# One layer of a hybrid encoder on one core: norm applied behind the projection, another order at the end of the output projection, gathers moved, the last expert by itself

## The chip, the core and the metric

The kernel runs on one core of a Trainium2 chip. A core has five engines with a queue each: TensorE (PE, matrix products into PSUM banks), VectorE (DVE), ScalarE (ACT), GpSimd (POOL) and SyncE (SP, which here only starts DMAs). They meet at semaphores only. PE loads the stationary operand of a product on its own track (PEld). The metric is the device time of one execution in microseconds; smaller is better.

## The reference

256 tokens (two tiles of 128, called t = 0 and t = 1) of width 2048, and 16 learned meta tokens in front of them, all float32:

```python
h = x + W_out @ [ RG_LRU(u) * gelu(yg) || diff_attention(q, k, v) ]   # u, yg, q, k, v = rmsnorm(h, norm1_g) @ W_in
xt = rmsnorm(h, norm2_g)
lg_g = xt @ rg_w + rg_b                       # 4 groups: the best one
lg_e = xt @ re_w + re_b                       # 4 experts in it: the best two, softmax of their logits
y = sum(gate[:, e] * ((silu(xt @ w_gate[e]) * (xt @ w_up[e])) @ w_down[e]) for e in range(16))
out = rmsnorm(h + y, final_g)
# rmsnorm(x, g) = x * rsqrt(mean(x * x) + 1e-6) * g
```

W_in is 2048 x 5120, W_out 2048 x 2048, and each of the 16 experts has three matrices of 2048 x 512 (4 MiB). The attention has 8 heads with two score maps each, the recurrent group 8 blocks of 128 channels. A norm is a factor of each token (1/rms) and a gain of each channel, so the factor may be applied to the products instead of to their input.

## The kernel before, in words

**Projection.** W_in comes in 40 chunks of 1 MiB, 24 for the heads (q, k and v of each) and 16 for the recurrent group, into a ring of three. ACT rounds a chunk to w_hi (L694), DVE takes the rest w_lo (L954). The activations are split in the same way into xt_hi (ACT, L701) and xt_lo (DVE, L966). PE adds three products of each: hi by hi (L1514), lo by hi (L1515), hi by lo (L1519). At the start x comes as two tiles; ACT squares each (L687), POOL raises the mean to the power -1/2 (L619), DVE multiplies (xn, L949), PE transposes xn (L1509), and only then are xt_hi and xt_lo made. Products leave PSUM by evictions on ACT, among them k_t, u_pad and yg_t. `keep_running(n)` is n products of a unit matrix that nobody reads (L1497), which fill PE's waits.

**Output projection.** W_out comes in 16 chunks q, four for each of four blocks of 512 columns. A chunk takes 16 products on w_hi (`by_hi`, L1689) and 8 on w_lo (`by_lo`, L1696), over both tiles. The accumulators of block b are two banks, `OUT_BANKS[b % 2]` = (5, 6) or (0, 1). When a block is done, DVE adds it to h_res (residual, L1159), PE transposes it (L1669) and, a chunk or two later, adds its part of the router's logits (L1675). ACT sums the squares and rounds h (hn_hi), DVE takes the rest (hn_lo, L1172).

**Routing.** Behind the last block come POOL's power (L670), the logits scaled by 1/rms plus bias (DVE, L1222), all pairs of logits compared by is_equal and is_gt (L1232 to L1238), the memberships, their prefix sums on PE (L1758), and the selection matrices (L1278).

**Experts.** The 16 experts are units k, four to a group g (a "quad"). A unit has twelve loads of 1 MiB: eight for the hidden part (gate and up, by pairs) and four for w_down. There are 14 slots and a few places more, which a fixed queue hands out; SyncE issues load n when PE has used what was in its slot (L519). PE does hidden products (L1810), transposes them (`turn`, L1820, which waits for ACT's copy gu_sb, L874), DVE makes h_f (L1336), PE does the down products (L1827), ACT and DVE split y in y_hi and y_lo, PE spreads it back to the tokens (`sums`, L1837) and DVE adds it to h_res (L1304). The inputs of the next quad are gathered by products with a selection matrix (L1783), eight gathers a quad; `next_gathers(k)` says which stand in unit k, the first two around `turn`, the others between the down products. `last_two` runs experts 14 and 15 (A and B) into each other: B's hidden part stands before A's down products, and B's down products come in eight half matrices (L1961) with sums of A and B between them. The final norm takes the first half of each token's square sum ahead of the second, and four stores of 0.5 MiB end the kernel.

## Time and profile before

| | us |
|---|---|
| median of 3 runs (lowest, highest) | 873.22 (872.91, 873.39) |
| profiled execution | 872.53 |
| its span, first to last instruction | 870.8 |
| PE busy (share of the span) | 832.9 (96%) |
| DVE, ACT, POOL busy | 412.5, 278.4, 45.0 |
| DMA | 266.42 MB, mean 306 GB/s |
| granted TensorE clock, mean | 0.992 |

The profile is of one execution, and times within it are from the span's start. Matmuls overlap, so that PE's busy time is not PE at its peak. A row of the timeline is one instruction or a run of like ones ("x8"); in brackets stands how long the engine had been idle before it and what released it. The granted clock is a share of 2.4 GHz. The DMA share is that of the core's 16 DMA engines.

### The profile page before, as it was taken

What the parts mean: (1) busy time and instruction counts of PE and PEld (TensorE: products, weight loads), DVE (VectorE), ACT (ScalarE), POOL (GpSimd) and SP (SyncE); (2) the same over time, 40 slices, a digit from 0 to 9 for tenths busy, and PEclk for the clock granted to TensorE, in tenths of its full rate; (3) what the DMA queues carried; (4) which work ended last, traced back from release to release, by engine and by line L of the source; (5) the groups of instructions that cost most, each with busy time, mean ns of one, the idle gap of its engine ahead of it and who ended that gap; (6) DMA issues with size and microseconds to landing.
All of it is one profiled execution on the core that took longest, in us unless ns stands there. A gap on an engine that the chain in (4) does not pass through costs nothing.

```text
span 870.8 us, 12296 instructions
## 1 busy us (share of the span) xinstructions
PE 832.9 (96%) x4941; PEld 548.3 (63%) x4941; DVE 412.5 (47%) x616; ACT 278.4 (32%) x451; POOL 45.0 (5%) x79
## 2 busy tenths in 40 slices
PE   7999999999999999999999999999999999888984
PEld 7999999999999988886433444434443444233331
DVE  6866666667787755557164133322233222321217
...
GB/s 257 143 150 144 145 145 144 146 153 203 164 178 178 118 289 345 235 252 395 399 382 392 421 421 420 422 422 420 421 421 421 421 421 421 422 422 421 421 413 129
DMA packets 127792, 266.42 MB, mean 306 GB/s; under 512 B 9618, under 2 KB 93683, under 8 KB 103411
## 3 DMA queue, kind: packets, MB, share of 16 engines
...
q8 instruction: 31, 0.51, 0.2%
...
q10 hardware_dynamic: 178, 0.05, 0.0%
...
## 4 chain that ended last, share of the span: by engine, by line
PE 72%; issue 11%; DMA 11%; DVE 4%; ACT 1%; POOL 0%; POOLq 0%; SPq 0%; DVEq 0%; ACTq 0%
PE ps L1810 21%; PE ps L1827 10%; PE ps L1514 9%; PE ps L1515 9%; PE ps L1519 9%; PE ps L1837 4%; DMA w_late<-in_exp_w_up 3%; DMA w_slot<-in_exp_w_down 3%; DMA w_slot<-in_exp_w_up 3%; PE ps L1783 2%; DMA raw<-in_w_in 1%; PE ps L1592 1%; PE ps L1570 1%; PE ps L1590 1%; DVE h_res L1317 1%
## 5 line engine op out<-in xcount | busy, mean ns | idle before, releaser
L1810 PE MATMUL ps<-w_slot,x_t 128*64 128x512 f32 x960 | 239.5, 600 | 7.3 <-DMA w_slot<-in_exp_w_up 6.2
L1514 PE MATMUL ps<-xt_hi,w_hi 128*128 128x272 f32 (+1 forms) x640 | 163.8, 291 | 2.5 <-DVE xt_lo L966 2.5
L1515 PE MATMUL ps<-xt_lo,w_hi 128*128 128x272 f32 (+1 forms) x640 | 160.4, 286 | 0.0
L1810 PEld LDWEIGHTS ps<-w_slot,x_t 128*64 128x64 f32 x960 | 75.6, 136 | 127.6 <-issue 126.8
L954 DVE TENSOR_TENSOR w_lo<-raw,w_hi 128x2048 fp32r<-128x2048 f32 x56 | 127.8, 2286 | 40.8 <-ACT w_hi L694 40.6
L1304 DVE SCALAR_TENSOR_TENSOR h_res<-ps,gates,h_res 128x1024 f32<-128x1024 f32 x60 | 76.8, 1283 | 127.8 <-PE ps L1837 127.8
L694 ACT ACTIVATE w_hi<-raw 128x2048 fp32r<-128x2048 f32 x56 | 107.1, 1915 | 91.2 <-DMA raw<-in_w_in 51.2
L1514 PEld LDWEIGHTS ps<-xt_hi,w_hi 128*128 128x128 f32 x640 | 121.0, 189 | 6.0 <-issue 5.6
L1515 PEld LDWEIGHTS ps<-xt_lo,w_hi 128*128 128x128 f32 x640 | 120.9, 189 | 0.3
L1827 PE MATMUL ps<-w_slot,h_f 128*64 128x512 f32 x424 | 96.2, 598 | 8.1 <-DVE h_f L1336 7.8
L1519 PE MATMUL ps<-xt_hi,w_lo 128*128 128x272 f32 (+1 forms) x640 | 87.8, 285 | 0.0
L874 ACT ACTIVATE gu_sb<-ps,tok 128x512 f32<-128x512 f32 x16 | 11.0, 688 | 237.5 <-PE ps L1810 237.5
L1519 PEld LDWEIGHTS ps<-xt_hi,w_lo 128*128 128x128 f32 x640 | 82.3, 189 | 0.0
L1827 PEld LDWEIGHTS ps<-w_slot,h_f 128*64 128x64 f32 x424 | 34.7, 136 | 58.5 <-issue 46.3
L1297 DVE TENSOR_TENSOR y_lo<-ps,y_hi 128x1024 fp32r<-128x1024 f32 x15 | 18.3, 1223 | 91.0 <-ACT y_hi L868 91.0
L1689 PE MATMUL ps<-w_hi,mix_hi 128*128 128x512 f32 x128 | 50.1, 392 | 0.0
L1689 PE MATMUL ps<-w_hi,mix_lo 128*128 128x512 f32 x128 | 49.9, 390 | 0.0
L868 ACT ACTIVATE y_hi<-ps 128x1024 fp32r<-128x1024 f32 x15 | 15.3, 1023 | 94.3 <-PE ps L1827 94.3
L1837 PEld LDWEIGHTS ps<-y_hi,back 64*128 64x128 f32 x120 | 11.2, 183 | 48.8 <-issue 24.3
L852 ACT ACTIVATE x_t<-ps,g2pc 128x256 f32<-128x256 f32 x64 | 25.5, 477 | 28.7 <-PE ps L1783 28.3
L1696 PE MATMUL ps<-w_lo,mix_hi 128*128 128x512 f32 x128 | 32.3, 393 | 0.0
L1837 PE MATMUL ps<-y_hi,back 64*128 64x512 f32 x120 | 29.8, 493 | 1.4 <-DVE h_res L1317 0.7
...
## 6 DMA issues: line engine op xcount, KB each, us to landing
...
```

The source lines that it names most:

```text
L694: eng.activation(w_hi[s][:, :, :], raw[s][:, :, :], ACT.Copy).then_inc(hi_ready, 1)
L852: eng.activation(x_row(g, kc), ps[:, (1, 7)[n % 2], j * QUAD * C:(j + 1) * QUAD * C].rearrange("p (u s) -> p u s", u=QUAD), ACT.Copy, scal ...
L954: eng.tensor_tensor(w_lo[s][:, :, :], raw[s][:, :, :], w_hi[s][:, :, :].bitcast(F32), ALU.subtract)\
L1304: return eng.scalar_tensor_tensor(out=h, in0=ps[:, bank:bank + 2, :], scalar=gates[:, t, ds(e, 1)], in1=h, op0=ALU.mult, op1=ALU.add).then ...
L1514: eng.matmul(o, w_hi[s][:, k, :], act_hi[:, k, t0:], start=(k == 0), stop=False, skip_group_check=True)
L1515: eng.matmul(o, w_hi[s][:, k, :], act_lo[:, k, t0:], start=False, stop=False, skip_group_check=True)
L1519: return eng.matmul(ps[:, acc, 0:act_hi.shape[2] - t0], w_lo[s][:, k, :], act_hi[:, k, t0:], start=False, stop=(k == KC - 1), skip_group_c ...
L1689: eng.matmul(ps[:, OUT_BANKS[b % 2][t], :], mix[:, c, t * P:(t + 1) * P], w, start=(j + cc + k == 0), stop=False, skip_group_check=True)
L1696: return eng.matmul(ps[:, OUT_BANKS[b % 2][t], :], mix_hi[:, c, t * P:(t + 1) * P], w, start=False, stop=(j == 3 and cc == 3), skip_group_ ...
L1810: ins = eng.matmul(ps[side * C:(side + 1) * C, bank, :], x(2 * j + c), w_slot[slots[side]][:, half, c * F:(c + 1) * F], start=(j + c == 0) ...
L1827: ins = eng.matmul(ps[side * C:(side + 1) * C, banks[b], :], h_f[:, f, :], w_slot[slot][:, b, side * F:(side + 1) * F], start=(f == 0), st ...
L1837: ins = eng.matmul(ps[:, bank + side, :], back[rows, t * P:(t + 1) * P], y[rows, i, :], start=(y is y_hi), stop=(y is y_lo))
```

## The change

**Front.** x comes as the first 1024 columns of both tiles, then chunk 0 of W_in, then two quarters. The gain of norm 1 and the meta tokens come on ACT's DMA queue. PE transposes x itself, without the norm, so that ACT's and DVE's splits don't wait for it. ACT takes the squares behind w_hi of chunks 1 and 2; POOL's power follows; DVE puts 1/rms on a diagonal, and PE spreads it in chunk 2 over all partitions (`spread_row`, then `rrow`). k_t, u_pad and yg_t are now evicted by DVE, times `rrow`; v is scaled at its transposition, and q by the scale of the softmax's input, which is now two instructions. `keep_running` is 8 + 6 + 6 instead of 24, and parts of a softplus stand later on DVE.

```diff
             eng = sp_e
-            eng.dma_start(metan[:, :], meta_tokens).then_inc(x_in[2], 16)
-            eng.dma_start(h_res[:, 0, :], x_rows[:, 0, :]).then_inc(x_in[0], 16)
-            eng.dma_start(h_res[:, 1, :], x_rows[:, 1, :]).then_inc(x_in[1], 16)
+            eng.dma_start(h_res[:, :, 0:D // 2], x_rows[:, :, 0:D // 2]).then_inc(x_in[0], 16)
...
+            load_qkv(0, 0)
+            for i in range(2):
+                cs = slice(D // 2 + i * D // 4, D // 2 + (i + 1) * D // 4)
+                eng.dma_start(h_res[:, :, cs], x_rows[:, :, cs]).then_inc(x_in[1 + i], 16)
...
+            eng.wait_ge(cols_ready, 1)
+            for c in range(KC // 2):
+                xt_high(c)
             hi(0, 0, 1)
...
+            for c in range(KC // 2, KC):
+                xt_high(c)
...
+            def spread_row():
+                eng.wait_ge(diag_ready, 1 + NT)
+                eng.matmul(ps[:, 7, 0:NM], ones[0:NM, :], at_m[:, 0:NM], start=True, stop=True, skip_group_check=True)
+                for t in range(NT):
+                    ins = eng.matmul(ps[:, 7, NM + t * P:NM + (t + 1) * P], ones[:, :], at_x[:, t, 0:P], start=True, stop=True,
+                                     skip_group_check=True)
+                ins.then_inc(row_spread, 1)
...
+            def k_out(h):
+                eng.wait_ge(chunk_done, 3 * h + 2)
+                eng.wait_ge(acc_out, 3 * h + 1)
+                eng.tensor_tensor(k_t[:, :], ps[:, 1, 0:T], rrow[:, :], ALU.mult).then_inc(acc_out, 1)
...
+                eng.tensor_tensor(u_pad[:, CONVW - 1:], ps[:, 0, 0:T], rrow[:, :], ALU.mult).then_inc(acc_out, 1)
...
+                eng.tensor_tensor(yg_t[:, b, :], ps[:, 1, 0:TX], rrow[:, NM:], ALU.mult).then_inc(acc_out, 1)
```

**Last block of the output projection.** Tile 0 keeps bank 0; tile 1 is accumulated in two halves of 256 columns in banks 1 and 6. In the block's first chunk all products of tile 0 stand first, then PE waits for the residuals of block 2. In the last two chunks everything of tile 0 comes before tile 1, and tile 1's last chunk goes half by half. SyncE gives the loads (7, 8, 9), (10, 11) and (14, 15, 16) free at the last three steps.

```diff
+        LAST_HALF = (1, 6)
...
-                    for t in range(NT):
+                    for t in range(1 if b == last and j == 0 else NT):
                         by_hi(q, cc, t)
+                if b == last and j == 0:
+                    eng.wait_ge(h_ready, NT * last)
+                    for cc in range(4):
+                        by_hi(q, cc, 1)
...
             q = N_OUT - 1
...
+            for i in range(2):
                 for cc in range(4):
-                    by_hi(q, cc, t)
...
+                    by_hi(q, cc, 1, (i,))
+                if i == 1:
+                    turn_half(0)
                 for cc in range(4):
-                    ins = by_lo(q, cc, t)
...
+                    ins = by_lo(q, cc, 1, (i,))
+                ins.then_inc(chunk_done if i else block_done, 1)
+                if i == 0:
+                    logits(last, 0)
```

PE before, first chunk (q = 12) of the last block; w_hi_57 and w_lo_56 are its two parts, tile 0 and tile 1 alternate in pairs:

```order
L1689 MATMUL ps<-w_hi_57,mix_hi 128x512
L1689 MATMUL ps<-w_hi_57,mix_lo 128x512
L1689 MATMUL ps<-w_hi_57,mix_hi 128x512
L1689 MATMUL ps<-w_hi_57,mix_lo 128x512
L1689 MATMUL ps<-w_hi_57,mix_hi 128x512
L1689 MATMUL ps<-w_hi_57,mix_lo 128x512
L1689 MATMUL ps<-w_hi_57,mix_hi 128x512
L1689 MATMUL ps<-w_hi_57,mix_lo 128x512
L1696 MATMUL ps<-w_lo_56,mix_hi 128x512 [waits lo_ready]
L1696 MATMUL ps<-w_lo_56,mix_hi 128x512 x7
```

PE after, in the same chunk, from the seventh product of tile 0; a name ending in 256 columns is tile 1:

```order
L1789 MATMUL ps<-w_hi_57,mix_hi 128x512
L1789 MATMUL ps<-w_hi_57,mix_lo 128x512
L1789 MATMUL ps<-w_hi_57,mix_hi 128x256 [waits h_ready]
L1789 MATMUL ps<-w_hi_57,mix_hi 128x256
L1789 MATMUL ps<-w_hi_57,mix_lo 128x256 x2
L1789 MATMUL ps<-w_hi_57,mix_hi 128x256 x2
L1789 MATMUL ps<-w_hi_57,mix_lo 128x256 x2
L1789 MATMUL ps<-w_hi_57,mix_hi 128x256 x2
L1789 MATMUL ps<-w_hi_57,mix_lo 128x256 x2
L1789 MATMUL ps<-w_hi_57,mix_hi 128x256 x2
L1789 MATMUL ps<-w_hi_57,mix_lo 128x256 x2
L1797 MATMUL ps<-w_lo_56,mix_hi 128x512 [waits lo_ready]
```

What was one run of sixteen products is now eight of tile 0, a wait for h_ready, and sixteen narrow ones of tile 1.

DVE before, from w_lo of chunk 12 (w_lo_56) to w_lo of chunk 14, with block 2's residuals:

```order
L954 TENSOR_TENSOR w_lo_56<-raw_55,w_hi_57 128x2048 [waits hi_ready]
L954 TENSOR_TENSOR w_lo_59<-raw_58,w_hi_60 128x2048 [waits hi_ready]
L1159 TENSOR_TENSOR h_res<-ps,h_res 128x512 [waits block_done]
L1159 TENSOR_TENSOR h_res<-ps,h_res 128x512 [waits chunk_done]
L954 TENSOR_TENSOR w_lo_62<-raw_61,w_hi_63 128x2048 [waits hi_ready]
```

After the change the same five stand there in the same order (as L975 and L1226): w_lo of chunk 13 (w_lo_59) stands ahead of the residuals that the new wait asks for.

**Routing.** The logits are not multiplied by 1/rms; the bias is multiplied by the root instead, which ACT takes (Sqrt), and POOL's power is gone. Four compares of a quarter and an eighth of the pairs each replace two compares, a product and a sum over all pairs. 1/rms itself is taken behind the selection, the selection's second tile is waited for apart (`gather_first`), and the softmax's Exp is one activation for each tile with 1/rms as its scale.

```diff
-            eng.wait_ge(h_ms, 1)
-            eng.tensor_tensor(stat[:, HRS:HRS + NT], stat[:, HRS:HRS + NT], stat[:, NH:NH + NT], ALU.pow)\
-               .then_inc(h_rstd, 1)
...
+                step.mark(eng.scalar_tensor_tensor(out=v[:, (NG + NE) * t:(NG + NE) * (t + 1)], in0=rb[:, :],
+                                                   scalar=stat[:, HRT + t:HRT + t + 1], in1=ps[:, LOGITS[t], 0:NG + NE], op0=ALU.mult, op1=ALU.add))
```

**Gathers.** Which gathers of the second quad stand in units 0 to 3; the slots' queue starts in another order.

```diff
-            split = (0, 0, 3, 6, GROUPS) if g == 0 else (0, 2, 4, 6, GROUPS)
+            split = (0, 0, 0, 4, GROUPS) if g == 0 else (0, 2, 4, 6, GROUPS)
...
-        queue, users = collections.deque(range(SLOTS)), {}
+        queue, users = collections.deque((*range(9), 13, *range(9, 13))), {}
```

**Last expert.** Experts 14 and 15 are no longer run into each other; `last_two` becomes `unit_last`, which does expert 15's hidden part, its transposition, four half downs, two more with the first sums between, and the rest. Tile 1's first half of the output is now scaled by ACT like tile 0's, and there are five stores.

```diff
+            def unit_last():
+                unit_hidden(B)
+                turn(S, B, 2)
                 eng.wait_ge(S.h_ready, B + 1)
...
+                for f in range(FC):
+                    ins = half_down(f, 0)
+                ins.then_inc(y_half, 1)
                 half_down(0, 1)
                 half_down(1, 1)
-                sums_b(0)
+                last_sums(0, 0)
                 half_down(2, 1)
+                last_sums(1, 0)
                 half_down(3, 1).then_inc(S.pair_used, FC)
-                for m in range(1, 4):
-                    sums_b(m)
+                for t in range(NT):
+                    last_sums(t, 1)
```

DVE before, from the last split of y's first half (y_lo of 512 columns); the four h_res rows at the end are expert 15's, yout is the first quarter of the output:

```order
L1304 SCALAR_TENSOR_TENSOR h_res<-ps,gates,h_res 128x1024 [waits combined_s] x3
L1454 TENSOR_TENSOR y_lo<-ps,y_hi 128x512 [waits y_hi_ready_s]
L1304 SCALAR_TENSOR_TENSOR h_res<-ps,gates,h_res 128x1024 [waits combined_s] x2
L1465 TENSOR_TENSOR yout<-h_res,fgain 128x1024 [waits added_s,fgain_out]
L1454 TENSOR_TENSOR y_lo<-ps,y_hi 128x512 [waits y_hi_ready_s]
L1304 SCALAR_TENSOR_TENSOR h_res<-ps,gates,h_res 128x1024 [waits combined_s]
L1472 TENSOR_SCALAR stat<-stat 128x1 [waits y_sq]
L1304 SCALAR_TENSOR_TENSOR h_res<-ps,gates,h_res 128x1024 [waits combined_s]
L1472 TENSOR_SCALAR stat<-stat 128x1 [waits y_sq]
L1304 SCALAR_TENSOR_TENSOR h_res<-ps,gates,h_res 128x1024 [waits combined_s]
```

DVE after, the same stretch; all h_res rows are expert 15's:

```order
L1530 TENSOR_TENSOR y_lo<-ps,y_hi 128x512 [waits y_hi_ready_s]
L1380 SCALAR_TENSOR_TENSOR h_res<-ps,gates,h_res 128x1024 [waits combined_s,fgain_out]
L1542 TENSOR_TENSOR yout<-h_res,fgain 128x1024 [waits added_s]
L1380 SCALAR_TENSOR_TENSOR h_res<-ps,gates,h_res 128x1024 [waits combined_s]
L1542 TENSOR_TENSOR yout<-h_res,fgain 128x1024 [waits added_s]
L1545 TENSOR_SCALAR stat<-stat 128x1 [waits y_sq]
L1530 TENSOR_TENSOR y_lo<-ps,y_hi 128x512 [waits y_hi_ready_s]
L1380 SCALAR_TENSOR_TENSOR h_res<-ps,gates,h_res 128x1024 [waits combined_s]
L1545 TENSOR_SCALAR stat<-stat 128x1 [waits y_sq]
L1380 SCALAR_TENSOR_TENSOR h_res<-ps,gates,h_res 128x1024 [waits combined_s]
```

The second yout is new, and y_lo of the second half (the last y_lo) now stands behind both adds of the first half and both yout.

## Rows read from the trace of the kernel before

**Rows 1.** The page's section 2: GB/s moved in each of 40 slices.

```profile
GB/s 257 143 150 144 145 145 144 146 153 203 164 178 178 118 289 345 235 252 395 399 382 392 421 421 420 422 422 420 421 421 421 421 421 421 422 422 421 421 413 129
```

**Rows 2.** Windows: start:end, length, busy us of PE, PEld, DVE, ACT, POOL; clock, DMA share, GB/s.

```profile
25.00:200.00 175.00, 175.00 (x1386) 166.91 (x1385) 112.24 (x198) 77.79 (x151) 4.85 (x7) 1.00 0.55 151
...
440.00:460.00 20.00, 18.48 (x96) 8.29 (x96) 16.05 (x13) 3.37 (x8) 0.00 (x0) 1.00 0.98 368
```

**Rows 3.** Timeline of the front: start us, us, engine line op, operands, count [idle before].

```profile
9.95 1.91 ACT L687 ACTIVATE junk<-h_res 128x2048 f32<-128x2048 f32 x1 [0.96 <-DMA h_res<-in_x]
...
15.12 4.47 ACT L701 ACTIVATE xt_hi<-ps,col 128x256 fp32r<-128x256 f32 x12
...
15.25 2.29 DVE L954 TENSOR_TENSOR w_lo<-raw,w_hi 128x2048 fp32r<-128x2048 f32 x1 [0.19 <-ACT w_hi L694]
...
17.46 6.36 DVE L966 SCALAR_TENSOR_TENSOR xt_lo<-ps,col,xt_hi 128x256 fp32r<-128x256 f32 x16
...
18.08 0.55 PE L1514 MATMUL ps<-xt_hi,w_hi 128*128 128x256 f32 x1 [2.48 <-DVE xt_lo L966]
...
26.10 0.29 PE L1514 MATMUL ps<-xt_hi,w_hi 128*128 128x272 f32 x1
```

**Rows 4.** Windows, the granted clock behind waits of PE (start and end).

```profile
18.00:19.00 1.00, 0.92 (x4) 0.95 (x5) 1.00 (x3) 1.00 (x4) 0.00 (x0) 0.50 1.19 289
...
21.00:22.00 1.00, 1.00 (x10) 1.00 (x10) 1.00 (x4) 0.43 (x2) 0.00 (x0) 0.97 1.00 51
...
860.00:861.00 1.00, 0.00 (x0) 0.00 (x0) 1.00 (x3) 0.90 (x3) 0.00 (x0) 0.87 0.00 0
```

**Rows 5.** Timeline, first chunk of the last block of w_out, PE and DVE.

```profile
367.04 0.39 PE L1689 MATMUL ps<-w_hi,mix_hi 128*128 128x512 f32 x1
...
368.77 2.29 DVE L954 TENSOR_TENSOR w_lo<-raw,w_hi 128x2048 fp32r<-128x2048 f32 x1 [5.01 <-ACT w_hi L694]
...
370.98 1.28 DVE L1159 TENSOR_TENSOR h_res<-ps,h_res 128x512 f32<-128x512 f32 x2
```

**Rows 6.** Timeline, from the last product of w_out to the first gather.

```profile
391.03 1.18 PE L1696 MATMUL ps<-w_lo,mix_hi 128*128 128x512 f32 x4
...
396.43 0.38 DVE L1222 SCALAR_TENSOR_TENSOR rt<-ps,stat,rb 128x20 f32<-128x20 f32 x2 [0.54 <-POOL stat L670]
...
396.84 0.33 DVE L1232 TENSOR_TENSOR rt<-rt 128x160 f32<-128x160 f32 x1
...
399.85 1.43 DVE L1278 TENSOR_TENSOR sel<-slot_no,rank_of 128x256 fp32r<-128x256 f32 x4
...
400.75 0.47 PE L1783 MATMUL ps<-sel,hn_hi 128*128 128x256 f32 x2
```

**Rows 7.** Timeline of SyncE's queue: two issues of expert weights.

```profile
444.88 0.33 SPq L519 DMA_DIRECT2D w_slot<-in_exp_w_up  x1
...
465.48 0.33 SPq L519 DMA_DIRECT2D w_slot<-in_exp_w_up  x1
```

**Rows 8.** Timeline of PE in unit 1, around the gathers.

```profile
453.53 3.70 PE L1827 MATMUL ps<-w_slot,h_f 128*64 128x512 f32 x16 [0.78 <-DVE h_f L1336]
...
457.16 0.50 PE L1783 MATMUL ps<-sel,hn_hi 128*128 128x256 f32 x2
```

**Rows 9.** Timeline of unit 13 (first two rows) and of the tail.

```profile
783.26 1.94 PE L1810 MATMUL ps<-w_slot,x_t 128*64 128x512 f32 x8 [0.49 <-DMA w_slot<-in_exp_w_up]
...
790.64 7.14 PE L1827 MATMUL ps<-w_slot,h_f 128*64 128x512 f32 x32 [1.38 <-DVE h_f L1336]
...
843.43 1.94 PE L1827 MATMUL ps<-w_slot,h_f 128*64 128x512 f32 x8 [0.24 <-DMA w_slot<-in_exp_w_down]
...
857.07 0.68 DVE L1454 TENSOR_TENSOR y_lo<-ps,y_hi 128x512 fp32r<-128x512 f32 x1
...
860.23 1.27 DVE L1304 SCALAR_TENSOR_TENSOR h_res<-ps,gates,h_res 128x1024 f32<-128x1024 f32 x1
...
863.40 2.48 DVE L1481 SCALAR_TENSOR_TENSOR yout<-h_res,stat,fgain 128x1024 f32<-128x1024 f32 x2
```

More of the change, by code:

```diff
@@ L1177, in _ @@
                 m = q + OUT_RING
-                if q % 4 == 3:
-                    residual(q // 4, 0)
-                    if q + 1 < N_OUT:
-                        residual(q // 4, 1)
+                if q % 4 == 3 and q + 1 < N_OUT:
+                    for t in range(NT):
+                        residual(q // 4, t)
                 if m < N_OUT:
@@ L1203, in _ @@
-            eng.wait_ge(h_half, 2)
-            eng.sem_inc(h_ready, 1)
-            rest(last, 0)
-            for i in range(2):
+                ins = eng.tensor_scalar(stat[:, HRS + t:HRS + t + 1], stat[:, HRS + t:HRS + t + 1], 1.0 / D, EPS, ALU.mult, ALU.add)
+                ins.then_inc(half_sq if t == 0 else dve_step, 1)
+            step.k += 1
+            step.wait()
+            w = rt[:, :, :, :].rearrange("p a b c -> p (a b c)")
+            rows = NT * (NG + 1)
+            more, beaten, v = w[:, 0:16 * rows], w[:, 160:160 + 4 * rows], w[:, 256:256 + 4 * rows]
@@ L1234, in _ @@
             step.wait()
-            step.done(eng.tensor_tensor(same.rearrange("p (r n) -> p r n", r=rows), same.rearrange("p (r n) -> p r n", r=rows),
-                                        tri[:, :].unsqueeze(1).to_broadcast([P, rows, 16]), ALU.mult))
-            step.done(eng.tensor_tensor(more, more, same, ALU.add))
             step.done(eng.tensor_reduce(beaten, more.rearrange("p (r j) -> p r j", j=4), AX.X, ALU.add))
```

604 lines of the change are left out of this document (331 added, 273 removed).

## Prediction

> **What bounds the kernel now.** I read the page's slices first, then the windows of each stage, then the timeline around the places that the change touches, and last SyncE's issues. The slices of moved bytes [rows 1] cut the run in two: up to slice 17 some 150 to 250 GB/s move, from slice 22 to 37 the figure stands at 420 to 422. The windows say who sets each part [rows 2]. From 25 to 200 us PE is busy 175.00 of 175 us at a granted clock of 1.00: the projection is PE's, and a microsecond that PE starts it earlier is a microsecond for what follows. Behind slice 22, at a constant 421 GB/s, the expert weights are the bound, 1 MiB each 1,048,576 B / 421 GB/s = 2.49 us, and PE waits for them. In between, at 440 to 460 us, the rate is 368 [rows 2]: SyncE can issue a load only when PE has used a slot. So what is won ahead of the experts reaches the end only as far as it makes these issues earlier, and behind the last load a tail stands alone.
>
> SyncE's issues [rows 7] tell which ones bind. I laid a line of 2.49 us per load backward from the full-rate part. Five issues come near it; the first and the third stand in the rows. The load issued at 465.48 is on the line, the one before it (ten us earlier) too, the one at 444.88 is 0.7 us ahead of it, and the two later ones (in the following two units) 0.2 and 1.7 us ahead. An issue that moves by s moves the stream by s less its lead, and the smallest of these gains is what the stream gains.
>
> All sums are made against the profiled execution: 872.53 us, of which the span is 870.8. The median of the runs, 873.22, is 0.69 above it, which I add at the end.
>
> **A. Front.** Today ACT squares x (second tile from 9.95, 1.91 us), then makes w_hi of chunk 0, then xt_hi; DVE makes w_lo at 15.25 (2.29) and then 16 xt_lo in 6.36 us, 0.40 each; chunk 1's products start at 26.10 [rows 3]. After the change no product waits for a norm. x's first half comes alone, so it lands no later than the first tile did (both are 1 MiB), about 3 us before the second. The next MiB, w_in chunk 0, lands where the second tile did, at 9.95. ACT: table 1.3 and eight xt_hi of 0.37 (4.47 / 12) to about 11.6, then w_hi 1.91 to 13.5. DVE: w_lo 2.29 to 15.8, then the second eight xt_lo, 8 x 0.40 = 3.2, to 19.05. PE has by then done the first eight rows of the product and follows: chunk 1 starts at about 19.6, 6.5 us earlier. Given back: in chunk 2 the row of 1/rms (three small products), its wait on squares, POOL's power and three DVE scalings, and the transposition of the parameters, about 0.9; a later first softmax, whose score waits for two bias steps, 0.2; the first LRU group, where u_pad now stands on DVE behind a w_lo, 0.3. The other moved evictions (k_out, yg_t; 0.4 each) I cost at nothing: from 25 to 200 us DVE is busy only 112.24 of 175 us [rows 2], and what hides them is PE's own work; if that cover fails, a head costs up to 0.4 and all eight 3.2. A = -6.5 + 1.4 = **-5.1**. Ends: -3 (PE's clock falls in the new wait for w_hi and evictions show) and -6.5.
>
> **B. Output projection and routing.** At the first chunk of the last block the t = 1 accumulator moves to banks 1 and 6. Bank 6 is the one that block 2 still holds for t = 1, so PE must now wait for its residual. PE's eight t = 0 products run from 367.04 to 368.85 [rows 5]. The residual is DVE's, and DVE is in w_lo of the next chunk from 368.77 (2.29 us) and adds the residuals only at 370.98, 1.28 for both: 372.26. So PE stands still 3.4 us, which nothing hides: all its later work in this stage is queued behind the wait. The order of DVE there is unchanged, and that w_lo hangs on ACT and on a DMA, not on PE; if PE comes 5 us earlier, all of them do. Bounds: 0 (if DVE got to the residual first) to 3.4; I take 3.4.
>
> Then the clock. Row 18 to 19 us has it at 0.50, which is the 1.2 GHz level, and 21 to 22 us at 0.97 again [rows 4]; PE had waited 2.48 us for DVE until 18.08 [rows 3]. At the end of the run, with PE's products over for a microsecond or two, 860 to 861 us shows 0.87. Both falls come behind waits no longer than this one, so I expect one here, worth what the first cost: some 3 us at half speed, 1.5 us. The ends are 0 and 1.5.
>
> The Trainium skill bears on this ("TensorE: Matmul & The Clock Gate", "HAM oscillation — how this bites in real kernels"): a PE that waits between bursts of products is throttled again and starts the next burst cold. By that rule the term is 1.5, without it 0. The rows at 18 us agree with the rule.
>
> The last block in halves: products of 256 columns in place of 512, logits of tile 0 and half of the transpositions put ahead of the last product: 0.4 + 0.9 + 0.3 = +1.6 to the end of the last chunk. Then the chain from the last product (391.03 + 1.18 = 392.2) to the first gather (400.75) takes 8.5 us today [rows 6]. It loses the wait for POOL's power (DVE's [0.54 <-POOL] at 396.43, 0.7 with its step), half of the residual and its transposition (0.6), half of four compares of 0.33 (0.65), two of the four selects before the first gather (0.7, half of 1.43) and two small casts (0.3): -3.0. Bounds of this item: -1.5 (the root on ACT brings a table load of 1.3 with it, and an Exp one more for the evictions) to -3.5. B = 3.4 + 1.5 + 1.6 - 3.0 = **+3.5**.
>
> **C.** PE enters the experts at -5.1 + 3.5 = -1.6.
>
> **D. Gathers and the stream.** Unit 1 today holds three gathers of the next group. The first begins as unit 1's hidden products end, when PE would wait for ACT's copy of them (0.7) anyway, and the second lies in the wait for h_f, of which 0.78 is still left at 453.53: without these two PE gains about 0.2. The third, from 457.16 to 458.2, stands between down products and costs its 1.05 [rows 8]. The change puts four gathers in unit 2 (three now) and four in unit 3 (two now), again two of each in the waits: one costs 1.05 in unit 2, two 2.1 in unit 3. So the five issues gain: at 444.88, before any gather, 1.6 + 0.7 = 2.3; the second 1.6 + 0.2 = 1.8; at 465.48 1.6 + 0.2 + 1.05 = 2.85; the fourth 1.8 + 0.2 = 2.0; the fifth 1.8 - 2.1 + 1.7 = 1.4. The smallest decides: D = **-1.4**. Had the gathers not moved, the fifth would gain 3.3 and the second 1.6, so moving them is worth next to nothing here.
>
> **E. Tail.** Take T, the landing of the last load that has only the last 4 MiB (the halves of the last down matrix) behind it: 843.43 today [rows 9]. Today the end is T + 27.4, since expert 15's hidden part was done before and PE has only down products left. Alone, expert 15's hidden part ends behind T: from the last pair of hidden products (783.26) to the first down product of the same expert (790.64) it is 7.4 us in an ordinary unit. Then four half downs (8 products are 1.94, so 3.7), so y's first half is ready at T + 11.1. PE then does two more half downs, two sums, two half downs; the second half of y is there at T + 16.9. DVE's order now has y_lo(1) behind add, yout, add and yout (four steps of 1.23 to 1.27): it ends at T + 19.9, today at 857.07 + 0.68, T + 14.3. Two sums and adds follow; the last add starts near T + 22.1, today at 860.23, T + 16.8: 5.3 later. Behind it the end is shorter: one yout of DVE in place of two of the 2.48 at 863.40, as ACT does the other, -0.6. E = **+4.7**. Ends: 3.2, if only y's first half counts, and 6.
>
> **Sum.** -1.4 + 4.7 = +3.3: execution 875.8, against the median 876.5, 0.38% above 873.22. A change under 0.2%, 1.75 us, I call none: that is about what can be told here.
>
> **Rivals.** *R1, the clock holds.* Then B is 2.0, C -3.1, the smallest gain 2.9, and the sum +1.8: 875.0, on the edge of no change. For it: the clock was 1.00 through the waits of the routing stage, where PE fills them itself; against: [rows 4], where PE did not.
> *R2, no wait at bank 6, the other sign.* If the residual is done when PE asks (the shift of ACT, DVE and the DMA against PE decides; the point is a lead of DVE over PE of 3.4 us), B is 1.6 - 3.0 = -1.4, C -6.5, D -6.3 by the fifth issue, and the sum -6.3 + 4.7 = -1.6: 871.6, faster. For it: the residual's inputs are ready at 367.2 and DVE was idle until 368.77; against: DVE takes its queue in order, and the w_lo stands first.
> *R3, the tail is dearer and the front wins less.* A = -3 and E = 6: C = +0.5, D = +0.7, sum +6.7: 879.9.
> *R4, the last expert's order costs only its hidden part*, E = 3.2: sum +1.8, 875.0.
> *R5, the change doesn't do what it says:* evictions moved to DVE hold PE in each head, and the front's gain is gone by 290 us: A = 0 gives D = +3.7, and with E 881.6. Against it is the idle third of DVE.
>
> **Chances.** Forecast 0.40, R1 0.17, R2 0.22, R3 0.08, R4 0.08, R5 0.05. R1 and R4 lie on the edge at 874.97 and are halved between slower and none. Slower by over 0.2%: the forecast less its lower edge, R3, R5 and half of R1 and R4, 0.55, less 0.04 for the ends of B and A, 0.51; within: the other halves and these edges, 0.24; faster: R2 and what A at -6.5 adds, 0.25. The likeliest case's own range is 874.5 to 878.5. For 8 in 10 the range reaches through R2 below, with room for A's and E's lower ends together (-1.4 and -1.5), and to R3 above: 869.0 to 879.9.
>
> **What would show it.** Front: chunk 1's first 272-column product near 19.6 us, and the same chunk boundaries 5 us earlier at 290. Bank 6: a gap of PE of 3.4 us in chunk 12, released by DVE's residual, and a granted clock of 0.50 behind it. Routing: last product to first gather in 5.5 us. Stream: the same load 1.4 us earlier at the end, with PE 1.6 earlier at 445. Tail: from the last hidden pair's landing to the end 32 us. The forecast is wrong if PE's gap isn't there, if the rate at 440 to 480 us stays as low as now although PE is early, or if the tail is under 30 us.

## The result: 882.11 us, 1.04% slower, and the profile after

The changed kernel takes 882.11 us (median of 4, 881.05 to 884.05), the kernel before, beside it, 873.11 (4 runs); the ratio is 1.0104 [1.0092, 1.0117], so the change costs 9.0 us. The forecast was 3.3 and slower: the sign is right, the size is not, and 882.11 lies above the range of 869.0 to 879.9.

The profiled execution took 882.09 us, its span is 880.3 (before 870.8), and the sums below explain these 9.5. From the page after, the span, the granted clock in tenths and the moved GB/s of 40 slices:

```profile
span 880.3 us, 12447 instructions
...
PEclk9999999999999999999999999999999999999997
...
GB/s 252 156 144 145 147 145 146 148 182 163 191 157 179 117 331 340 185 198 400 414 382 406 421 422 404 422 421 420 421 422 421 421 421 420 421 422 420 421 355 98
```

Slices 22 to 37 still stand at 420 to 422, as in [rows 1], with one 404 among them, so the experts' weights still bound that stretch. The end of the stream shows best in windows (columns as in [rows 2]). Before:

```profile
840.00:845.00 5.00, 4.76 (x24) 1.66 (x22) 0.84 (x2) 1.49 (x2) 0.00 (x0) 1.00 1.01 406
...
845.00:850.00 5.00, 4.32 (x26) 1.76 (x24) 2.68 (x3) 1.02 (x1) 0.00 (x0) 1.00 0.95 380
...
850.00:855.00 5.00, 5.00 (x28) 1.52 (x24) 4.47 (x5) 0.60 (x1) 0.00 (x0) 1.00 0.19 76
...
855.00:860.00 5.00, 3.23 (x20) 1.17 (x16) 4.90 (x6) 2.66 (x5) 0.00 (x0) 1.00 0.01 3
```

and after:

```profile
840.00:845.00 5.00, 5.00 (x26) 1.57 (x24) 2.04 (x2) 0.00 (x0) 0.00 (x0) 1.00 1.01 419
...
845.00:850.00 5.00, 5.00 (x26) 1.67 (x22) 1.81 (x2) 0.00 (x0) 0.00 (x0) 1.00 1.02 409
...
850.00:855.00 5.00, 3.56 (x18) 1.22 (x16) 1.67 (x3) 1.21 (x3) 0.00 (x0) 1.00 0.93 370
...
855.00:860.00 5.00, 4.20 (x20) 1.49 (x22) 0.71 (x2) 1.84 (x3) 0.00 (x0) 1.00 0.14 57
```

Before, (406 + 380 + 76 + 3) x 5 / 421 = 10.3 us of full rate lie behind 840, after it is (419 + 409 + 370 + 57) x 5 / 421 = 14.9: I call 850.3 and 854.9 the ends of the stream. It ends **4.6 us later** (forecast: 1.4 earlier), and from there to the end of the span it is 25.4 us instead of 20.5, a **tail 4.9 longer** (forecast: 4.7). The tail came as said; the stream is off by 6.0.

**Front.** The timeline after (start, length, engine, line, operands, count, idle before):

```profile
8.52 2.28 DVE L968 SCALAR_TENSOR_TENSOR junk_m<-metan 16x2048 f32<-16x2048 f32 x1 [8.40 <-DMA metan<-in_meta_tokens]
...
10.91 0.15 DVE L979 COPY col<-ps 128x16 f32<-128x16 f32 x1
...
11.09 3.02 ACT L690 ACTIVATE xt_hi<-ps,col 128x256 fp32r<-128x256 f32 x8 [1.36 <-DVE col L979]
...
15.97 0.38 PE L1586 MATMUL ps<-xt_hi,w_hi 128*128 128x256 f32 x1
...
22.18 0.29 PE L1586 MATMUL ps<-xt_hi,w_hi 128*128 128x272 f32 x1
```

Chunk 1 starts at 22.18, 3.9 us earlier than at 26.10 in [rows 3]; the forecast was 19.6. ACT had its table at 9.73, but xt_hi starts at 11.09: it waits for DVE's copy of the transposed parameters, and that stands in DVE's queue behind the square of the 16 meta tokens, 2.28 us. PE's first product is at 15.97. The lead shrinks behind it; the issue of a load of w_in at 102.60 is 2.1 earlier than before (104.65), and that of w_out's twelfth load, at 347.60, 0.6 earlier (348.17).

**Chunk 12**, PE and DVE, which answer to [rows 5]:

```profile
370.41 1.28 DVE L1226 TENSOR_TENSOR h_res<-ps,h_res 128x512 f32<-128x512 f32 x2
...
371.75 0.50 PE L1789 MATMUL ps<-w_hi,mix_hi 128*128 128x256 f32 x2 [3.29 <-DVE h_res L1226]
```

The forecast wait is there: 3.29 us, released by the residual, which DVE adds behind its w_lo. Then the windows behind it, and two of unit 1 of the experts:

```profile
373.00:374.00 1.00, 1.00 (x7) 1.00 (x6) 0.44 (x1) 1.00 (x3) 0.00 (x0) 0.50 0.00 0
...
458.00:460.00 2.00, 2.00 (x8) 0.73 (x6) 2.00 (x1) 0.00 (x0) 0.00 (x0) 0.50 1.01 426
...
462.00:464.00 2.00, 2.00 (x12) 0.79 (x11) 2.00 (x1) 0.00 (x0) 0.00 (x0) 1.00 1.04 434
```

From 373 to 374 us the granted clock is 0.50, the 1.2 GHz level, as forecast. That it is 0.50 again at 458 to 460, in unit 1, was not.

**The first gather**, PE, against 400.75 in [rows 6]:

```profile
404.38 0.36 PE L1921 MATMUL ps<-sel,hn_hi 128*128 128x256 f32 x1
```

PE is 3.6 us later here, and I had forecast 1.6 earlier. The last product of w_out in that trace:

```profile
397.71 0.72 PE L1797 MATMUL ps<-w_lo,mix_hi 128*128 128x256 f32 x4
```

It ends at 398.43, so the way from there to the first gather is 5.95 us, where it was 8.5 in [rows 6]: 2.6 less, of the 3.0 forecast. **Unit 1**, PE, against [rows 8], where 16 down products took 3.70 us:

```profile
453.99 0.66 PE L1957 MATMUL ps<-ident,gu_sb 128*128 128x128 f32 x4 [0.18 <-ACT gu_sb L904]
...
457.03 8.83 PE L1964 MATMUL ps<-w_slot,h_f 128*64 128x512 f32 x32 [2.39 <-DVE h_f L1412]
```

Without gathers the wait for h_f is a bare 2.39 us (before it had 0.78 left behind two gathers), and the 32 down products take 8.83 us. At full clock 32 of them take 7.14 [rows 9]. **SyncE's issues**, the first and the fifth of those spoken of:

```profile
448.50 0.33 SPq L516 DMA_DIRECT2D w_slot<-in_exp_w_up  x1
...
530.63 0.33 SPq L516 DMA_DIRECT2D w_slot<-in_exp_w_up  x1
```

The five moved from 444.88 to 448.50 (+3.6), 455.52 to 460.02 (+4.5), 465.48 to 469.33 (+3.9), 495.15 to 499.97 (+4.8) and 523.51 to 530.63 (+7.1). Less the leads of the forecast (0.7, 0, 0, 0.2, 1.7) the stream should end later by 4.6 by the fourth and 5.4 by the fifth; it is 4.6. So the fourth gives the measured end and the fifth, which the forecast took for the one that decides, doesn't: its lead was at least 2.5, not 1.7. With the other four the rule of leads gives the end of the stream within 0.3 us here and in 13 of the 15 traces of the experiments below; in two (old tail, y_lo moved) it gives 0.7 and 0.8 too much. So the rule held in the main, and what went into it was wrong.

**Tail**, against [rows 9]:

```profile
855.80 5.37 PE L2084 MATMUL ps<-w_slot,h_f 128*64 128x512 f32 x24 [1.38 <-DVE h_f L1412]
...
859.50 0.60 ACT L945 ACTIVATE y_hi<-ps 128x512 fp32r<-128x512 f32 x1 [3.15 <-PE ps L2084]
...
865.73 1.23 DVE L1542 TENSOR_TENSOR yout<-h_res,fgain 128x1024 f32<-128x1024 f32 x1
...
866.94 0.68 DVE L1530 TENSOR_TENSOR y_lo<-ps,y_hi 128x512 fp32r<-128x512 f32 x1
...
870.20 1.27 DVE L1380 SCALAR_TENSOR_TENSOR h_res<-ps,gates,h_res 128x1024 f32<-128x1024 f32 x1
```

y's second half is split at 866.94, behind yout at 865.73, and the last add follows at 870.20.

### The profile page after: what moved, and what is told of

The parts are those of the page before. It is cut to its first block, busy times and chain, and to the rows that moved or that the text cites. A ratio compares the mean times of both kernels' runs of the same rounds, so it can differ in the third digit from the quotient of the medians.

```text
span 880.3 us, 12447 instructions
## 1 busy us (share of the span) xinstructions
PE 839.4 (95%) x4988; PEld 551.8 (63%) x4988; DVE 420.1 (48%) x653; ACT 276.8 (31%) x437; POOL 43.0 (5%) x77
## 4 chain that ended last, share of the span: by engine, by line
PE 84%; DMA 5%; DVE 4%; SPq 3%; ACT 2%; issue 1%; ACTq 0%; DVEq 0%
PE ps L1947 24%; PE ps L1964 12%; PE ps L1591 8%; PE ps L1586 8%; PE ps L1587 8%; PE ps L1789 6%; PE ps L1974 4%; DMA w_slot<-in_exp_w_up 3%; PE ps L1797 3%; PE ps L1909 3%; DMA raw<-in_w_in 1%; PE ps L1674 1%; PE ps L1957 1%; SPq L466 1%; SPq L461 1%
## 5 line engine op out<-in xcount | busy, mean ns | idle before, releaser
L975 DVE TENSOR_TENSOR w_lo<-raw,w_hi 128x2048 fp32r<-128x2048 f32 x56 | 127.9, 2285 | 38.5 <-ACT w_hi L686 38.4
L1964 PE MATMUL ps<-w_slot,h_f 128*64 128x512 f32 x432 | 100.9, 614 | 10.8 <-DVE h_f L1412 10.8
L1789 PE MATMUL ps<-w_hi,mix_hi 128*128 128x512 f32 (+1 forms) x144 | 51.4, 373 | 3.3 <-DVE h_res L1226 3.3
L1789 PE MATMUL ps<-w_hi,mix_lo 128*128 128x512 f32 (+1 forms) x144 | 51.2, 371 | 0.0
L1974 PE MATMUL ps<-y_hi,back 64*128 64x512 f32 x128 | 32.5, 504 | 3.9 <-DVE y_lo L1530 3.2
L1797 PE MATMUL ps<-w_lo,mix_hi 128*128 128x512 f32 (+1 forms) x144 | 33.4, 374 | 0.0
```

Of the source, the lines that this page charges most:

```text
L975: eng.tensor_tensor(w_lo[s][:, :, :], raw[s][:, :, :], w_hi[s][:, :, :].bitcast(F32), ALU.subtract)\
L1789: eng.matmul(o, mix[:, c, t * P:(t + 1) * P], w[:, cols], start=(j + cc + k == 0), stop=False, skip_group_check=True)
L1797: ins = eng.matmul(o, mix_hi[:, c, t * P:(t + 1) * P], w[:, cols], start=False, stop=(j == 3 and cc == 3), skip_group_check=True)
L1964: ins = eng.matmul(ps[side * C:(side + 1) * C, banks[b], :], h_f[:, f, :], w_slot[slot][:, b, side * F:(side + 1) * F], start=(f == 0), st ...
L1974: ins = eng.matmul(ps[:, bank + side, :], back[rows, t * P:(t + 1) * P], y[rows, i, :], start=(y is y_hi), stop=(y is y_lo))
```

## Experiments

Theory: the 9 us are a lead that the front did not win, PE's wait in chunk 12 with the clock behind it, and the tail. Rival: the moved gathers cost it by a clock fall in unit 1. All ratios are to the kernel before, run beside each experiment; its median was 872.3 to 873.1 in these groups of runs, so a difference in us from the changed kernel's 882.11 is good to about 0.8. "Stream" and "tail" are the two figures from above, of each profiled execution.

### Parts taken out of the changed kernel

**The banks.** The second half of tile 1 goes to bank 5, which belonged to tile 0 and whose residual DVE adds first, and the wait for it moves behind three quarters of chunk 12's work:

```diff
-TURN_HALF, LAST_HALF = (4, 5), (1, 6)
+TURN_HALF, LAST_HALF = (4, 6), (1, 5)
 # chunk 12
-wait h_ready, NT * last
-by_hi t0; by_hi t1 (both halves); wait lo; by_lo t0; by_lo t1
+by_hi t0; by_hi t1 half 0; wait lo; by_lo t0; by_lo t1 half 0
+wait h_ready, NT * last - 1
+by_hi t1 half 1; by_lo t1 half 1
```

> The changed kernel, with the halves of tile 1 in banks 1 and 5 (TURN_HALF in 4 and 6) and, in the first chunk of the last block, everything that needs no residual ahead of the wait: hi of tile 0, hi of the first half, both lo parts, and only then a wait for the first residual of block 2. Theory (the wait at bank 6 costs 3.3 us of PE and the clock fall behind it 1.4, and all of it reaches the end of the stream, since SyncE's issues follow PE): no clock under 1.00 at 370 to 376 us, first gather 4 to 4.7 us earlier than 404.4, stream end and median 4 to 4.7 us earlier, 877.4 to 878.1. Rival (the shift only turns into waiting for weights, because the late issues of unit 3 bind on their own): first gather earlier, median within 1 us of 882.1.

Measured: 877.95 us, 1.0059 [1.0043, 1.0076], 4.2 below the changed kernel. PE in chunk 12 and in unit 1:

```profile
370.51 0.38 PE L1789 MATMUL ps<-w_hi,mix_hi 128*128 128x256 f32 x1 [0.28 <-DVE h_res L1226]
...
451.92 7.14 PE L1975 MATMUL ps<-w_slot,h_f 128*64 128x512 f32 x32 [2.39 <-DVE h_f L1412]
```

The wait is 0.28 us in place of 3.29, the granted clock stays 1.00 from 367 to 378, and the first gather is at 399.24, 5.1 earlier. Unit 1 has the same bare wait of 2.39, yet its 32 down products take 7.14: no fall. The stream ends at 848.6, 6.3 earlier. In this trace another fall stands in the tail:

```profile
850.00:855.00 5.00, 5.00 (x20) 1.45 (x18) 0.07 (x1) 0.60 (x1) 0.00 (x0) 0.68 0.03 11
```

and there PE, behind its wait for expert 15's h_f:

```profile
848.90 7.07 PE L2095 MATMUL ps<-w_slot,h_f 128*64 128x512 f32 x24 [1.38 <-DVE h_f L1412]
```

Here the tail is 27.4, 2.0 longer, and 1.7 of it are these 24 products, which take 5.37 in the changed kernel. So the wait at bank 6, with the clock behind it, costs nearly as much as the tail does, and a different order avoids it. The stretch from the issue of w_out's twelfth load (347.02) to the first gather is 52.22 us, 4.56 less than the 56.78 of the changed kernel; the wait is 3.01 of it, which leaves 1.55 for the clock.

**The clock.** 24 products of the unit matrix stand ahead of the wait, so that PE isn't idle until the residual is there:

```diff
+for _ in range(24): matmul(ps[:, 1, 0:P], ident, ident)
 wait h_ready, NT * last
```

> The changed kernel with 24 products that nobody reads (bank 1, some 2.9 us) ahead of the wait for block 2's residuals; the wait itself stays. Theory: the granted clock stays at 1.00 there and the 1.4 us that the fall cost come back, while the 3.3 us of standing stay: median 880.7. Rival (the fall comes from something other than PE's idleness, or it costs nothing on the path): clock 0.50 as before, 882.1.

Measured: 882.04, 1.0108 [1.0091, 1.0125]: nothing won. The clock in chunk 12 is 1.00. The products (recorded as two each) took longer than the 2.9 us that I had expected:

```profile
367.26 5.52 PE L1823 MATMUL ps<-ident 128*128 128x128 f32 x48
...
369.34 1.28 DVE L1226 TENSOR_TENSOR h_res<-ps,h_res 128x512 f32<-128x512 f32 x2
...
372.53 0.48 PE L1789 MATMUL ps<-w_hi,mix_hi 128*128 128x256 f32 x2
...
376.43 1.03 PE L1761 MATMUL ps<-ident,h_res 128*128 128x128 f32 x8
```

The residuals are there at 370.62 and PE goes on at 372.53, so the filling itself costs 1.9 us. What follows up to the transposition (L1761) takes 3.90 us; with the clock down it takes 5.41 in the changed kernel, from 371.75 to

```profile
377.16 1.04 PE L1761 MATMUL ps<-ident,h_res 128*128 128x128 f32 x8
```

So the fall costs **1.5 us**, as forecast, and the run hides it: from the twelfth load's issue (346.56) to the first gather (403.60) it is 57.04 us, 0.3 more than in the changed kernel. In unit 1 the clock stays at 0.50 longer besides:

```profile
456.27 10.06 PE L1966 MATMUL ps<-w_slot,h_f 128*64 128x512 f32 x32 [2.39 <-DVE h_f L1412]
```

That is 10.06 us in place of 8.83. The median of this run therefore says nothing of the price of the clock; the rows and the run with mended banks do.

**The gathers.**

```diff
-split = (0, 0, 0, 4, GROUPS) if g == 0 else (0, 2, 4, 6, GROUPS)
+split = (0, 0, 3, 6, GROUPS) if g == 0 else (0, 2, 4, 6, GROUPS)
```

> The changed kernel with the old distribution of the second quad's gathers (three in unit 1, three in unit 2, two in unit 3). Theory: in the changed kernel unit 1 has nothing to do in the wait for h_f (2.39 us) and the clock falls to 0.50 behind it, and units 2 and 3 hold three gathers between down products; with the old split the clock stays 1.00 at 457 to 462 us, the load issued at 530.6 goes out some 3.5 us earlier, and the stream ends 0.9 us earlier (the 465 us issue binds instead): 881.2, at most 880.4. Rival (the prediction's: the move is worth next to nothing): 882.1.

> The same kernel as a_split, in more rounds beside the kernel before, since its four times spread from 879.9 to 883.6. Theory (the gathers' move costs 1.1 us, as b_gather showed on the kernel before): 881.0. Rival (in the changed kernel, where PE comes 3.6 us later into the experts, the move is worth nothing): 882.1 or more.

Measured: 882.64, 1.0116 [1.0099, 1.0132] in the first and, with more runs, 880.23, 1.0094 [1.0077, 1.0111] in the second. Unit 1 of the first:

```profile
458.00:460.00 2.00, 2.00 (x10) 0.72 (x7) 2.00 (x2) 0.00 (x0) 0.00 (x0) 1.00 1.03 434
```

The clock is 1.00 there, the fifth issue is at 526.0 instead of 530.6, and the stream ends at 852.8 and 853.2, 2.1 and 1.7 us earlier. But the first gather is earlier too in these two traces, by 1.1 (403.26) and 0.8 (403.58), which the split can't have done. So the split is worth 1.0 and 0.9 of it. The times can't tell that from nothing: the intervals overlap that of the changed kernel, and the first trace is of the fastest of its runs (879.92).

**The tail.** The last two experts paired as before:

> The changed kernel with experts 14 and 15 run into each other again, as in the kernel before (order of loads, h_f2, back_b, sums, four stores). Theory: the tail from the end of the weight stream to the end is 25.3 us in the changed kernel and 20.3 before, so the median falls by 5.0: 877.1. Rival (the tail is long only because PE runs late against the stream, and the old order would be late as well): 879.5 to 882.

Measured: 877.34, 1.0052 [1.0035, 1.0069], 4.8 less; tail 20.1. The tail's 4.9 is confirmed. Then one edit in the order of DVE and ACT:

```diff
 for m, (t, j) in enumerate(...):
-    if m == 2:
-        last_rest(1)      # y's second half: y_hi, y_lo
     ...                   # add, yout
+    if m == 1:
+        last_rest(1)
```

> The changed kernel with y_lo of the second half ahead of tile 1's yout on DVE. Theory: y_hi of the second half is there at 865.2 and y_lo starts only at 866.94 behind the yout of 1.23 us; moved ahead, the last two sums and adds come 1.2 us earlier, and the median is 880.9. Rival (ACT's or the stores' chain sets the end): 882.1.

Measured: 880.68, 1.0095 [1.0079, 1.0112], 1.4 less, or 0.8 by the ratios, whose intervals overlap; the forecast of 1.2 is neither shown nor excluded by the times. DVE:

```profile
863.96 0.68 DVE L1530 TENSOR_TENSOR y_lo<-ps,y_hi 128x512 fp32r<-128x512 f32 x1
...
867.00 1.27 DVE L1380 SCALAR_TENSOR_TENSOR h_res<-ps,gates,h_res 128x1024 f32<-128x1024 f32 x1
```

y's second half is split 3.0 us earlier in the span (of which the stream's end is 1.1), and the tail is 23.3. That order is worth 2.1 of the tail. The other 2.8 I put down to the hidden part of expert 15, which now stands behind the stream; no run takes that alone.

**The meta square.** DVE's square goes behind the second half of xt_lo:

```diff
+lo(1, 1)
 junk_m = metan * metan, accumulated; stat = ... / D + EPS
-col, xt_lo, w_lo; lo(1, 1)
```

> The changed kernel with DVE's square of the meta tokens (2.28 us, waits for their DMA until 8.5) behind w_lo of chunk 1 instead of at the head of DVE's queue. Theory: the copy of the gains no longer stands behind it, xt_hi starts right behind ACT's table load at 9.8 in place of 11.1, chunk 1 starts 1.3 us earlier (20.9 in place of 22.2), and the median falls by up to 1.3: 880.8. Rival (w_in chunk 0's landing or the x quarters, which PE awaits until 13.6 and 14.9, set the start): 22.2 and 882.1.

Measured: 882.06, 1.0115 [1.0095, 1.0135]: nothing, as the rival says.

```profile
21.20 0.29 PE L1586 MATMUL ps<-xt_hi,w_hi 128*128 128x272 f32 x1
...
35.19 2.29 DVE L970 TENSOR_TENSOR w_lo<-raw,w_hi 128x2048 fp32r<-128x2048 f32 x1 [2.48 <-ACT w_hi L686]
...
44.61 0.33 PE L1659 MATMUL ps<-ident,a_sb 128*128 128x128 f32 x1 [1.60 <-DVE a_sb L1103]
```

Chunk 1 does start 1.0 earlier, at 21.20, but the w_lo of chunk 3 comes only at 35.19 and PE waits 1.60 for scores at 44.61 (0.29 in the changed kernel). Chunk 3's load is issued at 25.75 there. SyncE's queue shows why, next.

### Parts alone on the kernel before

**Front alone, gathers alone, tail alone:**

> The kernel before with the new front alone (x by halves, norm applied to the products, evictions of k, u_pad and yg_t on DVE, softplus later); output projection, routing, gathers and tail are the old ones. Theory: the front wins 3.9 us by chunk 1 and gives it back in chunk 2 (1.9), in the recurrent groups and the output projection (1.5 together), so PE enters the experts 0.5 us earlier and the median is 872.4, within 0.3 us of the kernel before. Rival (the prediction's term A): PE 5 us earlier, stream 3.3 to 5 us earlier, 868 to 870.

> The kernel before with the second quad's gathers split 0, 0, 4, 4 over units 0 to 3 and nothing else. Theory: unit 1 then has a bare wait of 2.4 us for h_f; the clock falls behind it in most executions (three of four traces so far: 32 down products take 8.7 to 10.1 us in place of 7.1) and units 2 and 3 hold three more gathers on PE's path, so the load issued at 523.5 goes out 2 to 3.5 us later; against its lead of 1.7 the median rises by 0.3 to 1.8: 873.2 to 874.7. Rival (the move frees PE in unit 1 and the issues at 455 to 465 bind): 1 us faster, 871.9.

> The kernel before with the last expert alone (unit_last, five stores) and nothing else. Theory: PE and the stream are untouched until unit 14; from the end of the stream to the end 25.3 us in place of 20.3: +5.0, 877.9. Rival (the interleaved order costs as much elsewhere, or the new tail is only long where PE is late): 873 to 875.

The tail alone costs 5.1 us (877.43, 1.0061 [1.0041, 1.0081]), the gathers alone 1.1 (873.45, 1.0014 [1.0003, 1.0025]), and the front alone 0.3, that is nothing: 872.57, 1.0004 [0.9993, 1.0015], as expected from the trace by then, where the forecast had a gain of 5.1. (The gathers' run also waits for its first loads in sixes in place of fours, as every run with a part of the change does.) In front alone SyncE's queue reads:

```profile
21.11 1.88 SPq L478 DMA_DIRECT2D rw<-in_router_e_w  x1
...
25.44 0.41 SPq L467 DMA_DIRECT2D raw<-in_w_in  x1
```

The load of chunk 3 of w_in, which goes out at 21.59 where nothing stands ahead of it (next run), is issued at 25.44, since it stands behind five small loads for the router and norm 2, one of which holds the queue for 1.88 us. The kernel before had them as well:

```profile
18.49 4.17 SPq L475 DMA_DIRECT2D rw<-in_router_e_w  x1
...
26.45 13.50 SPq L468 DMA_DIRECT2D raw<-in_w_in  x3
```

There chunk 1 started only at 26.10, so they cost nothing that shows.

**The small loads moved** behind the static loads of the attention, ahead of load_lru(0), and the meta square moved too:

```diff
-dma_start(rw, ...) x2; dma_start(g2pc, ...); dma_start(rb, ...) x2
 ...
+dma_start(rw, ...) x2; dma_start(g2pc, ...); dma_start(rb, ...) x2
 load_lru(0)
```

> The new front alone, as in b_front, with the meta square behind w_lo of chunk 1 and SyncE's five small loads moved away from ahead of chunk 3. Theory: in b_front chunk 3's load goes out at 25.4 though its buffer is free at about 22, since small loads stand ahead of it in SyncE's queue, and the first head's softmax hangs on it; with both edits chunk 1 starts at 21.2, chunk 3's load goes out at 21.3, the wait of PE for a_sb at 44 is gone, and the median is 1.3 below b_front: 871.2. Rival (a_meta's: what chunk 1 wins, DVE's chain takes back by 44 us whatever SyncE does): 872.5.

Measured: 872.14, 0.9994 [0.9983, 1.0005]: again nothing. SyncE and PE:

```profile
168.27 3.56 SPq L501 DMA_DIRECT2D rw<-in_router_e_w  x1
...
194.93 0.33 PE L1629 MATMUL ps<-ident,a_sb 128*128 128x128 f32 x1 [2.12 <-DVE a_sb L1079]
```

Chunk 3 is issued at 21.6 now, but at 168 us the same small load takes 3.56 us, delays a chunk's load there, and PE waits 2.12 us at 194.93. The delay had only moved. One step later, behind load_lru(0):

> The new front alone, with the meta square behind w_lo of chunk 1 and the five small loads behind the first recurrent group's loads. Theory: no wait of PE at 194; W_in's chunk boundaries at 101 us 3 us earlier than in the kernel before (b_front: 2.7), first gather 1.5 to 2 us earlier, median 871. Rival: as for best3, 872.3.

Measured: 871.17, 0.9980 [0.9968, 0.9992], first gather 1.8 us earlier than before. That is what the new front wins here with both moves, 1.7 us; the small loads alone were not moved in any run.

**Routing and halves alone**, with the mended banks:

> The kernel before with the new end of the output projection and the new routing alone, in the mended form (halves in banks 1 and 5, late wait). It isolates the prediction's terms +1.6 (halves) and -3.0 (routing). Theory (from a_bank against the kernel before: 52.22 us from the issue of W_out's eighth load to the first gather, in place of 52.58): 0.4 us won by PE, median within 0.4 us of the kernel before. Rival (the prediction's sum of the two terms, -1.4): 1.4 us faster.

Measured: 873.13, 1.0003 [0.9993, 1.0014], so nothing. PE's first gather:

```profile
399.53 0.36 PE L1884 MATMUL ps<-sel,hn_hi 128*128 128x256 f32 x1
```

From the issue of w_out's twelfth load (347.35; the expectations count it as the eighth) it is 52.18 us, against 52.58 before: 0.4 won, where 1.4 was forecast. A wait of 0.25 for the residual is in it, so the two parts themselves win 0.65.

### The parts put together

The changed kernel with the mended banks, the old gathers, the old tail, the meta square and the small loads moved ahead of load_lru(0):

> The changed kernel with four of its parts undone or mended: halves in banks 1 and 5 with the late wait (as in a_bank), the old split of the gathers, the old order of the last two experts, DVE's meta square behind w_lo of chunk 1 (as in a_meta), and SyncE's five small loads for the router and norm 2 moved from ahead of W_in's chunk 3 to ahead of the recurrent group's first load. Theory: 882.1 - 4.2 (bank) - 4.8 (tail) - 1.1 (gathers) - 1.3 (front) = 870.7, some 1.6 us faster than the kernel before (0.998). Rival (the new routing and the evictions on DVE cost as much as the front gives): 872 to 873, no difference.

Measured: 871.93, 0.9997 [0.9986, 1.0008]: no difference, where I had expected 870.7, with a wait of 1.19 at 193.9 as in the run above with the small loads at that place. And with the small loads behind load_lru(0):

> The kernel of run best, with SyncE's five small loads for the router and norm 2 behind the first recurrent group's loads (in a gap of 14 us) instead of ahead of them, where they made PE wait 1.2 to 2.1 us for a_sb at 194. Theory: the front's 1.3 us now survive to the output projection: that wait is gone, PE's first gather is 3 us earlier than in the kernel before (397.8), and the median is 870.5, some 1.8 us below it. Rival (what PE wins ahead of the experts doesn't reach the end, since SyncE's issues there have leads of their own): no difference, 872.

Measured: **870.69 us, 0.9972 [0.9962, 0.9982]**, 2.2 less than the kernel before and 11.4 less than the changed one.

```profile
369.45 0.39 PE L1803 MATMUL ps<-w_hi,mix_hi 128*128 128x256 f32 x1 [0.37 <-DVE h_res L1231]
...
398.16 0.36 PE L1946 MATMUL ps<-sel,hn_hi 128*128 128x256 f32 x1
```

The wait in chunk 12 is 0.37, the first gather is 2.6 us earlier than before, the stream ends at 847.7 (-2.6), and the tail is 20.7, against 20.5 before.

## Where the prediction held and where it failed

**E, tail, +4.7: right**, 4.9 in the trace, 5.1 alone and 4.8 when undone. If the last load's landing moved with the stream, from 843.43 to about 848.0 (an estimate), the last add starts 22.2 behind it, as forecast (22.1). The order on DVE, one of the two causes named, is worth 2.1. R4 falls.

**B, the wait at bank 6, 3.4: right**, 3.29, and DVE's w_lo ahead of the residual was its reason. R2, which needed a lead of DVE, falls. **The clock, 1.5: right** in kind and size. The granted clock was 0.50 behind that wait in all six traces with it idle (waits of 3.13 to 3.37 us), and R1 falls. The Trainium skill says that PE, left waiting between bursts of products, is throttled again and starts the next burst cold ("TensorE: Matmul & The Clock Gate", "HAM oscillation — how this bites in real kernels"). The trace agrees: 5.41 us in place of 3.90 for the same products.

**B, the rest, -1.4: half the size.** From the twelfth load of w_out to the first gather the stage cost 56.78 - 52.58 = +4.2, where B said 3.5. Less 3.3 for the wait and 1.5 for the clock, the rest is -0.6, and in the run of these parts alone -0.65. The way from the last product to the first gather won 2.6 of the 3.0; the halves cost 2.0 in place of 1.6.

**A, front, -5.1: failed, and it is the largest miss.** It measured -0.6 in the profiled execution. Single traces differ here: the twelfth load of w_out goes out at 346.56 to 347.60 in seven traces of the changed kernel and its variants with this front untouched, and at 347.16 to 349.29 in four with the old one, which by their means makes -1.0. Two terms of the sum were off.
- The start of chunk 1 gained 3.9 and not 6.5. I had not counted DVE's meta square ahead of the copy on which ACT waits: 1.0, by the run that moves it (21.20). Even there xt_hi starts only at 9.69, behind PE's transpositions and the table load, where the forecast needs it at 8.6.
- Given back were not 1.4 but 3.3. By the issue at 102.60 (before 104.65) 2.05 of the 3.9 were left: chunk 2 had got longer, and the load of chunk 3 stands behind the five small ones in SyncE's queue, which I had not read at all although they stood in the trace of before. How much is due to each is not separated; with both the meta square and the small loads moved, that issue is at 100.96. From there to 180.52 (182.57) nothing is lost, so the evictions of k cost nothing, as forecast. The recurrent groups took 95.32 us (180.52 to 275.84) in place of 94.41 (182.57 to 276.98), 0.9 more, of which I had 0.3; it is 95.3 to 95.6 in ten traces with the new front, and 94.4 in two with the old one. The evictions of u_pad and yg_t on DVE stand there, but no run takes them out, so the cause is open, as is that of the last 0.6 lost before 347.60.

The ends of -3 and -6.5 were too narrow. R5, with the gain gone by 290 us, had the right size for A (0) and the nearest time, 881.6, but that is in part luck: it put the loss into evictions in each head, and from 102.60 to 180.52, over heads alone, nothing was lost; and it knew nothing of unit 1.

**C failed with A.** PE enters the experts 3.6 late, not 1.6 early: 4.5 of these 5.2 are A, 0.7 B.

**D failed by C and by one effect of its own.** The move of the gathers I costed at next to nothing because two of them lie in the wait for h_f. I did not ask what else their place in the wait does: it keeps PE busy. With the new split the clock fell in unit 1 in 6 of the 7 traces taken, with the old one in none of 10. One fall is 8.83 - 7.14 = 1.7 us. What the gathers cost PE itself was right: counted from the first gather, the second to fifth issue come 0.1, 1.45 and 0.5 earlier and 1.8 later than before in the run with mended banks, which had no fall (forecast 0.2, 1.25 and 0.2 earlier, 1.9 later). In the changed kernel the last three come 1.7 later than that, which is the fall. Why the run with mended banks did not show it is open.

The sum: the stream ends 4.6 later, of which 3.6 are PE's later entry and 1.0 the gathers' move, which also costs 1.1 alone; with the tail's 4.9 that is the 9.5 of the span. Of the 6.0 by which the forecast missed the stream, 5.2 are C and 0.8 the gathers, to which it gave 0.2. The parts alone (tail 5.1, gathers 1.1, front 0.3, routing 0.3, banks 4.2 when undone) make 11 us, more than the 9.0 of all. Part of it may be counted twice, as the trace with mended banks also lacks the fall in unit 1; the rest is not shown.

## What to carry to other kernels

Read the DMA-issuing queue as an engine: a few small loads ahead of a large one can take back what an earlier start wins, and moving them elsewhere only moves the delay unless the place has slack. Compare two traces from a milestone right ahead of the edit, not from their start: with the old split of the gathers, 0.8 and 1.1 us of what the stream gained lay ahead of the edit. Look also whether products that fill a wait end with it. Work that stands in a wait of PE has two values, its own time and PE's clock; price both before it is moved. A wait that a new bank assignment creates is read from the order of the engine that frees the bank, not from the length of its operation, and splitting the work so that its independent half stands ahead of the wait removes it.

## What the runs showed of the chip

Behind a bare wait of 2.39 us in unit 1, the granted clock went to 0.50 in 6 of 7 traces, and behind 3.13 to 3.37 us in chunk 12 in all six that had it. In the run with mended banks unit 1 was spared, and the clock fell behind a wait of 1.38 us in the tail (0.68 over 850 to 855), where seven traces with the same wait had the full clock (24 products in 5.37 us, against 7.07). So the same wait was followed by a fall in one trace and not in another; what decides it, no run shows. A DMA's time in SyncE's queue was not one number either: the same router load took 4.17 us before, 2.47 after, 1.88 in front alone and 3.56 at 168 us, while most loads of a MiB took 0.33 to 0.51.
